# Attention's second half: head 4's map inside the projection loop, the first heads' root before head 5's exponentials, output-projection parts spread one, one and two

## The edit

`combine(4)` moves from the loop of heads 4 to 7 into the last step of the QKV loop, ahead of that step's split. `root_of_heads(0)` moves ahead of `exponentials(5)`. Of the output projection's parts 0 to 3, the loop over the heads now does one after head 5 and one after head 6 (two and two before), and parts 2 and 3 follow head 7; the splits on ScalarE and VectorE that refill these slots move with them. The transposes ahead of the turn of the last heads go from 36 to 4.

```diff
@@ ScalarE
+            root_of_heads(0)
             exponentials(5)
-            root_of_heads(0)
             for h in range(4, H):
                 turned_probs(h)
                 square_out(h)
@@
                 if h == 4:
                     hT_of_heads(0)
                 elif h < H - 1:
-                    for p in range(2 * h - 10, 2 * h - 8):
-                        split_hi(act_e, Before, 2 * FIRST_WO + p + PART_SLOTS)
+                    split_hi(act_e, Before, 2 * FIRST_WO + h - 5 + PART_SLOTS)
             root_of_heads(1)
             hT_of_heads(1)
-            for p in range(4, 4 * WO_BLOCKS):
+            for p in range(2, 4 * WO_BLOCKS):
@@ VectorE
                 if k in SCORES_AT:
                     scores(SCORES_AT[k])
+                if n == 4 * QKV_BLOCKS - 1:
+                    combine(4)
                 split_lo(dve, Before, 2 * FIRST_QKV + PART_SLOTS + n)
             head_out(3)
             for h in range(4, H):
                 if h + 1 < H:
                     scores(h + 1)
-                combine(h)
                 if h == 4:
                     scale_heads(0)
                 else:
+                    combine(h)
                     head_out(h - 1)
                 if h == 5:
                     lo_of_heads(0)
                 if h > 5:
-                    for p in range(2 * h - 12, 2 * h - 10):
-                        split_lo(dve, Before, 2 * FIRST_WO + p + PART_SLOTS)
+                    split_lo(dve, Before, 2 * FIRST_WO + h - 6 + PART_SLOTS)
             head_out(H - 1)
             scale_heads(1)
             lo_of_heads(1)
+            for p in range(2, 4):
+                split_lo(dve, Before, 2 * FIRST_WO + p + PART_SLOTS)
@@ TensorE
                 if 5 <= h < H - 1:
-                    for p in range(2 * h - 10, 2 * h - 8):
-                        wo_part(part_ready(Before, 2 * FIRST_WO + p), p, range(TC)).then_inc(part_used, 1)
-            keep_running(36, 6)
+                    wo_part(part_ready(Before, 2 * FIRST_WO + h - 5), h - 5, range(TC)).then_inc(part_used, 1)
+            for p in range(2, 4):
+                wo_part(part_ready(Before, 2 * FIRST_WO + p), p, range(TC)).then_inc(part_used, 1)
+            keep_running(4, 6)
             turn_heads(1)
             keep_running(14, 6)
```

## What the kernel has to compute

```python
s = einsum('bhmqd,bhmkd->bhmqk', qb, k) * scale + bias_table[...]
s = where(rel >= 0, s, -inf)
p = softmax(s, axis=-1)
p = p[:, :, 0] - lam * p[:, :, 1]          # the two maps combined
o = einsum('bhqk,bhkd->bhqd', p, v)
...
o = rms_norm(o, subln_g) * (1.0 - lambda_init)   # per head
return o @ w_o                                   # 1024 x 1024
```

## Where the time went without the edit

| | |
|---|---|
| median of 3 executions | 1318.46 us (1318.02 to 1323.45) |
| the profiled execution's own time | 1323.22 us |
| its span | 1321.4 us |
| mean granted TensorE clock | 0.981 |
| PE busy | 1261.6 us (95%) |
| DVE busy | 1025.3 us (78%) |
| ACT busy | 872.3 us (66%) |
| attention after the QKV parts | about 427 to 480 us of the span |

### Profiler output for the unedited kernel

How to read it: one execution, slowest core, us unless ns; L and a number is a source line. 1 busy time by engine, 2 the same in 40 slices (tenths; PEclk the granted TensorE clock), 3 DMA queues, 4 the chain that set the end, 5 groups by cost and what they waited for, 6 DMA issues and landing times.

```text
span 1321.4 us, 20460 instructions
## 1 busy us (share of the span) xinstructions
PE 1261.6 (95%) x7041; PEld 1086.9 (82%) x7041; DVE 1025.3 (78%) x1272; ACT 872.3 (66%) x1077; POOL 71.6 (5%) x75
## 2 busy tenths in 40 slices
PE   2899999999998799999999999999999999999995
PEld 2788888888897588898898898898898898898894
DVE  7966555555557656889989989989989989989994
ACT  8726544444556544778778778778777777777783
POOL 4725000000000001000000000000000000000000
PEclk8899999999999898999999999999999999999997
DMA  6069956553560042999999999999999999999950
GB/s 129 33 173 355 335 189 190 185 187 109 177 238 1 9 168 99 395 383 350 330 375 333 341 376 337 334 379 334 334 381 338 330 382 341 327 380 337 334 203 34
DMA packets 132523, 349.00 MB, mean 264 GB/s; under 512 B 22384, under 2 KB 63536, under 8 KB 121008
## 3 DMA queue, kind: packets, MB, share of 16 engines
q1 hardware_dynamic: 132464, 348.24, 74.1%
HBM read 343.22 MB, written 2.62 MB: 262 GB/s over the span
## 4 chain that ended last, share of the span: by engine, by line
PE 87%; DVE 7%; ACT 4%; issue 1%; DMA 0%; SPq 0%; DVEq 0%; ACTq 0%
PE ps L1939 26%; PE ps L1941 25%; PE ps L1940 25%; PE ps L1756 4%; PE ps L2210 2%; DVE xin L1329 1%; DVE bp L1334 1%; PE ps L1814 1%; PE ps L2251 1%; PE ps L2252 1%; ACT gain L759 1%; PE ps L1828 1%; DVE xn L1374 1%; PE ps L1885 1%; ACT hi L462 1%
## 5 line engine op out<-in xcount | busy, mean ns | idle before, releaser
L468 DVE TENSOR_TENSOR lo<-raw,hi 128x1024 fp32r<-128x1024 f32 (+1 forms) x668 | 754.2, 1170 | 199.1 <-ACT hi L462 183.0
L462 ACT ACTIVATE hi<-raw 128x1024 fp32r<-128x1024 f32 (+1 forms) x674 | 674.3, 1019 | 300.0 <-PE ps L1941 298.9
L1939 PE MATMUL ps<-hi,xeT_hi 128*128 128x512 f32 (+1 forms) x768 | 288.0, 375 | 0.0
L1941 PE MATMUL ps<-hi,xeT_lo 128*128 128x512 f32 (+1 forms) x768 | 285.1, 371 | 0.0
L1940 PE MATMUL ps<-lo,xeT_hi 128*128 128x512 f32 (+1 forms) x768 | 284.9, 371 | 0.0
L1941 PEld LDWEIGHTS ps<-hi,xeT_lo 128*128 128x128 f32 x768 | 144.2, 188 | 20.2
L1939 PEld LDWEIGHTS ps<-hi,xeT_hi 128*128 128x128 f32 x768 | 144.5, 188 | 19.5
L1940 PEld LDWEIGHTS ps<-lo,xeT_hi 128*128 128x128 f32 x768 | 144.3, 188 | 19.7
L1939 PE MATMUL ps<-hi,turned_hi 128*128 128x512 f32 x352 | 137.7, 391 | 2.7 <-issue 2.7
L1941 PE MATMUL ps<-hi,turned_lo 128*128 128x512 f32 x352 | 137.8, 392 | 0.0
L1940 PE MATMUL ps<-lo,turned_hi 128*128 128x512 f32 x352 | 137.8, 391 | 0.0
(11 more groups left out here) (318 smaller groups left out, 1359.4 us busy)
## 6 DMA issues: line engine op xcount, KB each, us to landing
raw<-in_moe_w_gate_up_dram SPq DMA_DIRECT2D x256, 512.0 KB, 6.0
raw<-in_moe_w_down_dram SPq DMA_DIRECT2D x88, 1024.0 KB, 7.0
raw<-in_moe_w_gate_up_dram SPq DMA_DIRECT2D x128, 384.0 KB, 4.7
raw<-in_ffn_w_gate_up_dram SPq DMA_DIRECT2D x44, 512.0 KB, 6.0
raw<-in_attn_w_qkv_dram SPq DMA_DIRECT2D x24, 512.0 KB, 4.7
raw<-in_ffn_w_down_dram SPq DMA_DIRECT2D x22, 512.0 KB, 4.5
raw<-in_ssm_w_glu_dram SPq DMA_DIRECT2D x16, 512.0 KB, 6.8
raw<-in_attn_w_o_dram SPq DMA_DIRECT2D x8, 512.0 KB, 11.4
```

Source lines behind the costliest of these rows:

```text
L462: nc.scalar.activation(hi[at.slot(p)][:, 0:at.width(p)], raw[r][:, cols], ACT.Copy).then_inc(hi_ready, 1)
L468: dve.tensor_tensor(lo[at.slot(p)][:, 0:at.width(p)], raw[r][:, cols], hi[at.slot(p)][:, 0:at.width(p)].bitcast(F32), ALU.subtract).then_i ...
L1939: mm(o, left[0], right[0], start=first, stop=False)
L1941: return mm(o, left[1], right[0], start=False, stop=last)
```

## A guess before measuring

TensorE bounds the kernel almost everywhere, except attention's second half, where it waits on VectorE and ScalarE; 1.9 + 3.6 - 0.6 + 0.5 = 5.4 us less gives 1313.0 us, 0.4% less, range 1310.3 to 1316.8 us.

## On the chip

The edit saved 0.61% of the run time.

| | before | after |
|---|---|---|
| median | 1318.31 us (1318.02 to 1323.45, 6 executions) | 1312.51 us (1311.23 to 1315.29, 6 executions) |
| ratio | | 0.9939, 95% interval 0.9919 to 0.9959 |
| span of the profiled execution | 1321.4 us | 1309.5 us |
| mean granted TensorE clock | 0.981 | 0.987 |
| PE busy | 1261.6 us | 1250.4 us |

The median came within half a microsecond of the predicted 1313.0 us, but the ratio says 0.6% faster, beyond half a per cent, on which I had put the smaller chance. The ratio is not the quotient of the two medians, which is 0.9956. The executions of each kernel fall into two groups (1318.0 to 1318.5 and 1323.1 to 1323.5 us before, 1311.2 to 1313.0 and 1315.2 to 1315.3 us after); between the lower groups lie 6.4 us, between the upper ones 8.0 us.

What follows compares the result with a forecast made beforehand.

Steps and rivals of the forecast that it cites:

- the smaller chance: Whole kernel: faster by over 0.5%, 1311.9 us or less, given chance 0.29; within 0.5% was given 0.67.
- the early map brings little to the end: Second half of attention: head 4's map comes about 4.8 us earlier, but little of that reaches the end.
- the root saves more: ScalarE: moving the root takes a 1.28 us table load between head 4's squares and head 6's exponentials off the chain.
- The first failing step: VectorE: head 5's scores come later by the 1.9 us that making head 4's map takes.
- the 0.6 us put for the map: ScalarE: its copy of head 4's turned map comes only 0.6 us earlier.
- The second failing step: TensorE in the second half of attention: a shorter stretch at half clock may give 0.5 us.
- The new wait for map 6: TensorE: one part no longer quite covers the wait for head 6's map, so 0.6 us is put back.
- The parts and the fill: After the loop of heads: two parts run where 36 transposes of 4.09 us filled time; 4 stay, saving 3.6 us.
- the first term: TensorE: head 5's output products, at 443.20 us before, start about 1.9 us earlier.
- The feared way to a slower kernel: Shorter cover keeps half clock through four parts, costing 10.9 us against 5.4 gained, about 1324 us; slower: chance 0.04.

## Review

### Why the kernel became faster, and where the prediction was off

The kernel became faster because the stretch from head 5's scores to the second half of the output projection is 7.17 us shorter (34.06 us against 41.23), for two reasons of about equal size. With only map 4 and the root moved the stretch was 4.16 us shorter and the kernel's ratio 0.9954; with only the parts and the fill changed it was 3.61 us shorter and the ratio 0.9965.

**The first half needs the root and the map together.** The prediction said that the early map brings little to the end and that the root saves more. With the root alone moved the stretch was 2.55 us shorter, although TensorE still waited 5.95 us for map 4. With the map alone moved it was 0.24 us longer, although that wait was gone. With both it was 4.16 us shorter. So the map is worth nothing by itself and 1.61 us once the root is out of its way. ScalarE ended last when the map alone moved: it made head 5's exponentials and the root, with its table load, before it copied map 4. The Trainium skill (ScalarE: Activation LUTs, Table sets: the hidden batching unit) advises batching calls by table set; here the three loads of this stretch all stay, and the gain is that two of them, 1.28 us each, run while ScalarE would wait for head 5's maxima.

**The first failing step: "the scores of head 5 come later on VectorE by the map's own 1.9 us", and with it the 0.6 us put for the map.** The scores came 0.64 us later (430.21 against 429.57 us). I added the map's work to a queue that wasn't full: before, VectorE stood idle for 2.21 us just ahead of the split that precedes the scores, and the early map ran for the most part in that gap. The timeline of VectorE in the kernel before:

```profile
428.10 1.22 DVE L468 TENSOR_TENSOR lo<-raw,hi 128x1024 fp32r<-128x1024 f32 x1 [2.21 <-ACT hi L462]
429.24 0.42 DVE L1516 COPY qT<-ps 128x256 f32<-128x256 f32 x1
429.57 0.41 DVE L1487 TENSOR_TENSOR v<-ps,xn 128x256 f32<-128x256 f32 x1
```

and after:

```profile
426.89 0.18 DVE L1501 RECIPROCAL asm<-asm 128x4 f32<-128x4 f32 x1 [1.04 <-ACT gain L759]
...
428.75 1.22 DVE L468 TENSOR_TENSOR lo<-raw,hi 128x1024 fp32r<-128x1024 f32 x1
429.88 0.42 DVE L1515 COPY qT<-ps 128x256 f32<-128x256 f32 x1
430.21 0.41 DVE L1486 TENSOR_TENSOR v<-ps,xn 128x256 f32<-128x256 f32 x1
```

ScalarE copied map 4 0.97 us earlier and not 0.6 (434.28 against 435.25). The line before:

```profile
435.25 0.47 ACT L759 ACTIVATE xn<-ps 128x384 f32<-128x384 f32 x1
```

The root's leaving shortened ScalarE's way from head 5's exponentials to this copy by 1.61 us (1.77 against 3.38). Had the scores come 1.9 us later, the copy would have come 0.3 us later, so the 0.6 us doesn't follow from the prediction's own delay. Head 4's output products, which come next, started 1.35 us earlier, because before they stood behind head 6's scores at half clock as well. The prediction had no such wait in its chain. The table load of 1.28 us behind head 4's squares is gone too, and head 5's output products came 2.72 us sooner behind the scores (13.31 us against 16.03), where I had said 1.9. The root alone made them 1.08 us sooner, and the map added 1.65 us to that.

**The second failing step: "a shorter stretch at half clock may give 0.5 us".** With map and root moved it gave 1.43 us. The granted clock was 0.50, which is 1.2 GHz, over 433 to 439 us and again over 443 to 446 us before. The first of these stretches stayed in every version that I traced. The second is what went: the way from head 5's output products through two parts to the turn of map 6 took 7.69 us before and 6.26 us with map and root moved (6.24 with the root alone). The four traced versions that kept the root in its place all kept the second stretch, and the four that moved it all lost it. Why it goes with the root isn't shown; TensorE's two waits ahead of it were shorter (1.04 and 0.17 us with the root alone, 1.47 and 0.82 us before). Its price isn't fixed: with only the transposes cut from 36 to 4, which come later, the same way took 6.99 us, and by that trace the stretch cost 0.73 us. So of the 1.43 us some 0.7 may belong to the execution and not to the change. The trace shows the two levels that the Trainium skill names (TensorE: Matmul & The Clock Gate, What's actually happening), and no window that stays between them.

**The new wait for map 6 was sized well.** I had put 0.6 us. With one part instead of two in front of it, the turn of map 6 comes 0.97 us later than one full-clock part would allow (4.50 us behind head 5's output products against 3.53, the 6.26 us above less one part of 2.73); behind it ScalarE's copy is ready sooner (TensorE waits 0.84 against 1.26 us for it), which gives 0.36 back. That leaves 0.61 us.

**The parts and the fill were sized well.** I had said 3.6 us, and alone they gave 3.61. The pair is what counts. With 4 transposes but the parts in their old place, the way from head 7's output products to part 4 was 1.34 us longer, since the turn waits for the scaled heads anyway and the clock falls meanwhile; with the parts moved but 36 transposes kept, the stretch was 3.49 us longer than with 4. Real work of 5.5 us took the place of filler of 4.09 us.

The terms in sum: 2.72 + 1.43 - 0.61 + 3.61 = 7.15, against a measured 7.17; predicted were 1.9 + 0.5 - 0.6 + 3.6 = 5.4. The shortfall of 1.8 us (0.8 in the first term, 0.9 in the second) is what kept the forecast within half a per cent. I had also tied a larger gain to a full clock and no new wait; the clock still fell once and the wait for map 6 came, and the ratio is 0.9939 all the same. That the median came so close to the predicted time was luck: the two medians lie 5.8 us apart, while the stretch shortened by 7.17.

**The feared way to a slower kernel**, one part per head too thin to bring the clock back, didn't come: with only the parts and the fill changed the clock was full again before the turn of map 6, and the stretch was shorter by the full 3.6 us.

### What to carry to other kernels

Before adding moved work to an engine's queue, look at the idle time ahead of the instruction it is put before: work that fits the gap costs its neighbours only what sticks out. The longest wait of the bottleneck engine may not be the place to begin if the result, once early, stands in the next engine's queue. Here removing the wait alone gave nothing, moving the item that blocks that queue gave 2.55 us, and both together gave 4.16. Filler work marks a place for real work: move ready work there first, and only then cut the filler. A single trace's distance carries the clock's luck as well, here up to 0.7 us; compare a place behind and a place ahead of the edit before putting a difference down to it.

### What the runs showed of the hardware

TensorE's clock fell without one long wait. With the map early the engine had 1.14 and 1.94 us of idle time with a turn of 0.55 us between them, and the granted clock fell to 0.50 in the window from 431 to 432 us, about 4 us behind head 5's scores. With 5.95 us of idle time at a stretch it fell about 5.5 us behind them in the kernel before, and about 4 us behind them in the version that differs from it only in the later transposes. With the same instructions up to there, the two falls and rises of this stretch all came about 1.5 us sooner in the second of these: the first fall, for one, lies in the window of 431 to 432 us and not of 432 to 433, behind scores that start 0.48 us later.

In the gather of the experts' tokens the clock fell while the engine was busy (2.00 of 2.00 us over 504 to 506 us, with 0.58 granted), after a wait of 1.24 us. It fell there in the profiled executions of four versions (the kernel before, the parts and fill changed alone, map and root moved, the map moved alone) and not in those of the other four, with the same instructions in front of it. What decides between these I haven't tested. The Trainium skill (TensorE: Matmul & The Clock Gate, What's actually happening) says that the point of transition varies with the run, and the trace agrees, with the 1.5 us above.

A table load held ScalarE for no longer than the load: the root started at 430.32 us behind a load begun at 429.02. The Trainium skill (ScalarE: Activation LUTs, What ACT_TABLE_LOAD costs) gives 1283 ns for the load, which the trace bears out with 1.28 us, and a further drain of about 1.4 us for each switch, of which this trace shows none behind the load.
